# adaLN rows by plain fp32 products in four column groups, with a new order of units and fillers

### What is the reference?

```python
def trunk_layer(x, cvec, lp, layer, ctx):
    mod = (jax.nn.silu(cvec) @ lp['ada_w'] + lp['ada_b']).reshape(*cvec.shape[:-1], 1, 6, D_MODEL)
    sh1, sc1, g1, sh2, sc2, g2 = (mod[..., i, :] for i in range(6))
    y, new_ctx = mixer(rms_norm(x, lp['norm1_g']) * (1 + sc1) + sh1, lp, layer, ctx)
    x = x + g1 * y
    h = rms_norm(x, lp['norm2_g']) * (1 + sc2) + sh2
    if layer % 2 == 0:
        f = swiglu(h, lp['ffn_w1'], lp['ffn_w3'], lp['ffn_w2'])
    else:
        f = moe_swiglu(h, lp['moe_router'], lp['moe_w1'], lp['moe_w3'], lp['moe_w2'])
    return x + g2 * f, new_ctx
```

### What was edited?

- An adaLN tile is no longer split. TensorE multiplies the raw fp32 tile as it arrived with a stationary operand of 32 columns (`sil32`, two of them in use), and each of the four pieces of a tile goes to its own 32 partitions of the PSUM bank, so to its own group of 32 columns of the array.
- The four partial rows lie in four groups of partitions. The copy out takes all 128 partitions, and the product that turns the rows to columns also sums them. Units that stay rows (the gates g1, g2) now get that second product too, 512 wide. The bias is no longer added by a product: it comes in by rows turned once at the start and an addition on VectorE, or for the gates as one more row of the product that spreads them.
- The norm scales x by its rstd on VectorE and transposes the result, in place of a product with a diagonal.
- The splits skip the adaLN tiles, and run up to four tiles ahead of the tile in use as the `hi` slots allow. The copy of a full unit out of PSUM is issued ahead of the next splits, the turned columns' behind them.
- Units, fillers, and the places of three branch products (`PRODUCT_AT`; before at `b_up0`, `b_up1` and `a_n0`) are laid out anew. The number of units and of bytes stays.

The diff, cut to its core (old lists of `mixer_units` and `FILL` left out; PE, ACT and DVE follow the same lists):

```diff
+ORDER = ('D C B c0 m4 c1 Q m5 K V *c d0 m6 d1 m7 b0 *d b1 m8 *b a0 m9 a1 m11 n2 n0 m10 n1 n3 *a', 'B C D c0 V K c1 Q *c m4 d0 m5 d1 b0 *d m6 b1 m7 *b a0 a1 m9 m10 m8 m11 *a')
...
-ADA_EARLY = 6
-ADA_SHARE = ((0, 0.5, 0.7), (0.26, 0.48, 0.54))
...
+WHOLE = {FIRST[_u] + _i for _u in ADA_ROW for _i in range(2)}
+SPLIT = [_t for _t in range(FIRST["ffn", 1]) if _t not in WHOLE]
...
+def tile_before(t):
+    n = split_no(t)
+    return t - HI if t >= FIRST["ffn", 1] else SPLIT[n - HI] if n >= HI else None
...
+def splits_ahead(at, t):
+    out = []
+    for w in range(at, t + 4):
+        if w in WHOLE:
+            continue
+        old = tile_before(w)
+        if old is not None and old >= t:
+            break
+        out.append(w)
+    return out
...
+PRODUCT_AT = [{"b_T0": 2, "b_up1": 3, "a_n0": 1}, {"b_up0": 2, "b_up1": 3, "a_n0": 1}]
+BR_LO = {3: 2, 2: 4, 1: 6, 0: 8}
...
-        ada_hl = place("ada_hl", [P, 4 * KT + P], F32R)
-        ada_h0 = place("ada_h0", [P, 4 * KT + P], F32R)
+        sil32 = place("sil32", [P, KT, 32])
+        adabc = place("adabc", [P, L, 48])
...
+                if c // 2 in (2, 5):
+                    r = 32 * ((c // 2 == 5) * 2 + c % 2)
+                    act.copy(grow[r:r + G, lu, :], B[r:r + G, 2 * (n % 2) + 1, :]).then_inc(S["unit_out"], 2)
+                    return
...
-                    row = B[0:4, 2 * (n % 2), :]
-                    if c // 2 in (2, 5):
-                        r = 32 * ((c // 2 == 5) * 2 + c % 2)
-                        act.copy(grow[r:r + 4, lu, :], row).then_inc(S["unit_out"], 2)
-                    else:
-                        act.copy(adarow[64:68, :], row).then_inc(S["ada_row"], 1)
+                    act.copy(adarow[:], B[:, 2 * (n % 2), :]).then_inc(S["ada_row"], 1)
...
-                    split_to(t + HI)
+                    if first:
+                        evac_pending()
+                    split_ahead(t)
+                    if not first:
+                        cols_pending()
+                    if last:
+                        full[0] = u
...
+            for i, c in enumerate((4, 5, 10, 11)):
+                act.dma_start(grow[32 * i + G:32 * i + G + 1, :, :],
+                              T["ada_b"][:, 512 * c:512 * c + 512].unsqueeze(0)).then_inc(S["adab_in"], 16)
...
-                    split_to(HI)
                     prelude = Units(PRELUDE)
-                    run(prelude.take(2))
+                    rows_only(prelude.take(3))
+                    act.wait_ge(S["cols_psum"], 2)
+                    act.copy(colp[:], X[:, 3, 0:82 * L].rearrange("p (l n) -> p l n", l=L))
+                    act.copy(adabc[:], X[:, 3, 82 * L:130 * L].rearrange("p (l n) -> p l n", l=L)).then_inc(
+                        S["cols_sb"], 1)
+                    rows_only(prelude.take(1))
                     for g in range(G):
                         norm_sums(g)
-                    run(prelude.take(1))
-                    act.wait_ge(S["cols_psum"], 2)
-                    act.copy(colp[:], X[:, 3, 0:82 * L].rearrange("p (l n) -> p l n", l=L)).then_inc(S["cols_sb"], 1)
-                    run(prelude.take(5))
-                    split_to(8 + HI)
-                    finish_units()
+                    rows_only(prelude.take(4))
+                    evac_pending()
+                    split_to(8 + 1)
+                    cols_pending()
...
-                dve.tensor_scalar(diag[:, g, :], ident, rstd[:, g:g + 1], None, ALU.mult).then_inc(S["diag_ready"], 1)
+                dve.tensor_scalar(xsq[:, g, :], x[:, g, :], rstd[:, g:g + 1], None, ALU.mult).then_inc(S["xn_ready"], 1)
...
+                both = modcol[:, l, 2 * which:2 * which + 2, :, :].rearrange("p s k g -> p (s k) g")
+                chain(dve.tensor_tensor(both, both, bc(adabc[:, l, 24 * which:24 * which + 16], G), ALU.add))
...
-                    pe.wait_ge(S["diag_ready"], i + g + 1)
+                    pe.wait_ge(S["xn_ready"], i + g + 1)
                     for k in range(4):
                         kk = 4 * (q // 2) + k
-                        ins = pe.matmul(x_bank(q)[:, k * P:(k + 1) * P], x[:, g, kk * P:(kk + 1) * P], diag[:, g, :],
-                                        start=True, stop=True)
+                        ins = pe.transpose(x_bank(q)[:, k * P:(k + 1) * P], xsq[:, g, kk * P:(kk + 1) * P], ident)
...
-                bank = B[:, 2 * (n % 2), :]
-                if first:
-                    pe.matmul(bank, tab[32 * lu:32 * lu + 12, C_SELB + 4 * c:C_SELB + 4 * c + P],
-                              adarow[32 * lu:32 * lu + 12, :], start=True, stop=False)
-                wait_tile(t)
-                wh, wl = parts(t, 4, 512)
+                pe.wait_ge(RAW_IN[t % RAW], 16 * (t // RAW + 1))
+                w = raw[:, t % RAW, :].rearrange("p (k n) -> p k n", n=512)
                 for k in range(4):
-                    kk = 4 * (4 * (not first) + k)
-                    pe.matmul(bank, ada_hl[:, kk:kk + P], wh[:, k, :], start=False, stop=False)
-                    ins = pe.matmul(bank, ada_h0[:, kk:kk + P], wl[:, k, :], start=False, stop=(last and k == 3))
+                    ins = pe.matmul(B[32 * k:32 * k + 32, 2 * (n % 2), :], sil32[:, 4 * (not first) + k, :], w[:, k, :],
+                                    start=first, stop=last)
                 tile_done(ins)
...
+                if u in ADA_ROW:
+                    n, c = NUMBER[u], u[2]
+                    pe.wait_ge(S["ada_row"], ADA_ROW[u])
+                    if c // 2 in (2, 5):
+                        r = 32 * ((c // 2 == 5) * 2 + c % 2)
+                        ins = pe.matmul(B[r:r + G, 2 * (n % 2) + 1, :], tab[:, C_SEL:C_SEL + G], adarow[:], start=True,
+                                        stop=True)
+                    else:
+                        for q in range(4):
+                            ins = pe.matmul(B[:, 2 * (n % 2) + 1, 2 * q:2 * q + 2], adarow[:, q * P:(q + 1) * P],
+                                            tab[:, C_SEL:C_SEL + G], start=True, stop=True)
                     ins.then_inc(S["ada_cols"], 1)
...
                 def fill(step):
+                    if step in PRODUCT_AT[l]:
+                        branch_product(PRODUCT_AT[l][step])
                     run(units.take(FILL[step][l]))
```

More of the change, by code:

```diff
@@ L63, with mixer_units @@
 N_OUT = 4
[L66 to L73, removed]
-    return out
-def mixer_units(l):
-    if l == 0:
-        ada = [("ada", 0, c) for c in range(4, 12)] + [("ada", 1, c) for c in range(ADA_EARLY)]
-    else:
[L81 to L91, removed]
-ADA_EARLY = 6
-ADA_SHARE = ((0, 0.5, 0.7), (0.26, 0.48, 0.54))
+ORDER = ('D C B c0 m4 c1 Q m5 K V *c d0 m6 d1 m7 b0 *d b1 m8 *b a0 m9 a1 m11 n2 n0 m10 n1 n3 *a', 'B C D c0 V K c1 Q *c m4 d0 m5 d1 b0 *d m6 b1 m7 *b a0 a1 m9 m10 m8 m11 *a')
+def mixer_units(l):
+    out = []
+    for name in ORDER[l].split():
+        kind, c = name[0], name[1:]
+        if kind in "mn":
+            out.append(("ada", l + (kind == "n"), int(c)))
+        elif kind == "*":
+            out.append(("br", l, "abcd".index(c)))
+        elif kind in "CDBQKV":
+            out.append(("in", l, "CDBQKV".index(kind)))
+        else:
+            out.append(("gate", l, 2 * BR_ORDER.index("abcd".index(kind)) + int(c)))
+    return out
 PRELUDE = [("ada", 0, c) for c in range(4)]
@@ L141, in t_ffn, with split_no, hi_of, splits @@
     return FIRST["ffn", l]
-ADA_COLS = {}
+ADA_ROW = {}
 for _u in sorted(NUMBER, key=NUMBER.get):
-    if _u[0] == "ada" and _u[2] // 2 not in (2, 5):
-        ADA_COLS[_u] = len(ADA_COLS) + 1
+    if _u[0] == "ada":
+        ADA_ROW[_u] = len(ADA_ROW) + 1
+WHOLE = {FIRST[_u] + _i for _u in ADA_ROW for _i in range(2)}
+SPLIT = [_t for _t in range(FIRST["ffn", 1]) if _t not in WHOLE]
+def split_no(t):
+    return t - sum(w < t for w in WHOLE)
+def hi_of(t):
+    return split_no(t) % HI
+def tile_before(t):
+    n = split_no(t)
+    return t - HI if t >= FIRST["ffn", 1] else SPLIT[n - HI] if n >= HI else None
+def splits(at, t):
+    return [w for w in range(at, t) if w not in WHOLE]
+def splits_ahead(at, t):
+    out = []
+    for w in range(at, t + 4):
[6 more added lines that the diff above has]
+    return out
+def first_in(l):
+    return next(u for u in mixer_units(l) if u[0] == "in")
 def last_unit(l, b):
@@ L178 @@
 FILL = {
-    "c_in": (2, 2), "c_glu": (3, 2), "d_pd": (1, 0), "c_conv": (7, 7), "c_ln": (2, 1), "c_op": (4, 2),
[4 rows of a table removed]
-}
+    "c_in": (4, 5),
+    "c_glu": (1, 1),
+    "d_pd": (5, 5),
+    "c_conv": (3, 3),
+    "c_ln": (2, 1),
+    "c_op": (0, 0),
+    "b_z0": (2, 1),
+    "b_zT0": (1, 0),
+    "b_up0": (2, 1),
+    "b_T0": (0, 1),
+    "b_sm0": (1, 1),
+    "b_pT0": (1, 1),
+    "b_o0": (2, 1),
+    "b_z1": (1, 3),
+    "b_zT1": (3, 1),
+    "b_up1": (0, 1),
+    "b_T1": (0, 0),
+    "b_sm1": (1, 2),
+    "b_pT1": (2, 1),
+    "b_o1": (0, 0),
+    "a_n0": (0, 0),
+    "a_T0": (0, 0),
+    "a_sm0": (2, 2),
+    "a_wT0": (1, 0),
```

(109 more changed lines are left out.)

34 lines of the change are left out of this document (10 added, 24 removed), and 4 rows, old and new, of the table FILL.

### What does the profiler show before the change?

One profiled execution on the slowest core, in us unless ns is written; L12 is line 12 of the kernel. 1 busy time (PEld: TensorE's weight loads), 2 busy tenths in 40 slices (PEclk: granted clock), 3 DMA queues, 4 the chain that ended last, 5 costly groups with the idle time before them and its releaser, 6 DMA issues.

```text
span 2020.9 us, 22905 instructions
## 1 busy us (share of the span) xinstructions
PE 1874.7 (93%) x8579; PEld 1512.7 (75%) x8579; DVE 1473.4 (73%) x1128; ACT 1193.3 (59%) x1072; POOL 143.8 (7%) x177
## 2 busy tenths in 40 slices
PE   6999988789998898878799999999999999999996
PEld 4877676668887676656688888888888888888885
DVE  4776767554546855555588888988889888888885
ACT  5546556344435354443476777767777677776773
POOL 2340010200002500100000000000000000000000
PEclk9999999889999999979699999999999999999998
DMA  9556666435554464435199999999999999999993
GB/s 314 179 173 208 232 237 208 136 128 185 178 176 140 154 210 156 136 117 172 46 348 342 358 364 349 349 342 357 361 352 346 342 360 361 345 355 342 359 358 142
DMA packets 227624, 521.31 MB, mean 258 GB/s; under 512 B 8820, under 2 KB 15368, under 8 KB 227568
## 3 DMA queue, kind: packets, MB, share of 16 engines
q1 hardware_dynamic: 224640, 513.70, 73.0%
q0 software_dynamic: 2672, 6.72, 1.3%
q10 hardware_dynamic: 256, 0.13, 0.0%
HBM read 518.26 MB, written 2.26 MB: 258 GB/s over the span
## 4 chain that ended last, share of the span: by engine, by line
PE 79%; DVE 12%; ACT 4%; issue 2%; POOL 1%; DMA 1%; SPq 0%; DVEq 0%; ACTq 0%; POOLq 0%
PE B L1653 17%; PE B L1655 17%; PE B L1654 17%; PE X L1653 5%; PE X L1655 5%; PE X L1654 5%; DVE lo L1083 4%; DVE conv L1240 2%; PE B L2045 2%; ACT hi L671 2%; PE B L1723 2%; PE B L1724 1%; PE X L1695 1%; PE X L2088 1%; DVE yacc L1587 1%
## 5 line engine op out<-in xcount | busy, mean ns | idle before, releaser
L1083 DVE TENSOR_TENSOR lo<-raw,hi 128x2048 fp32r<-128x2048 f32 x491 | 1112.2, 2283 | 263.6 <-ACT hi L671 261.3
L671 ACT CAST hi<-raw 128x2048 fp32r<-128x2048 f32 x491 | 932.7, 1904 | 509.8 <-PE B L1655 382.7
L1653 PE MATMUL B<-hi,xg_hi 128*128 128x512 f32 x896 | 358.7, 400 | 7.4 <-DVE lo L1083 6.6
L1655 PE MATMUL B<-hi,xg_lo 128*128 128x512 f32 x896 | 350.2, 391 | 0.0
L1654 PE MATMUL B<-lo,xg_hi 128*128 128x512 f32 x896 | 350.1, 391 | 0.0
L1653 PE MATMUL B<-hi,hT_hi 128*128 128x512 f32 (+2 forms) x704 | 277.0, 393 | 16.3 <-DVE lo L1083 12.8
L1654 PE MATMUL B<-lo,hT_hi 128*128 128x512 f32 (+2 forms) x704 | 271.0, 385 | 0.0
L1655 PE MATMUL B<-hi,hT_lo 128*128 128x512 f32 (+2 forms) x704 | 270.6, 384 | 0.0
L1653 PEld LDWEIGHTS B<-hi,xg_hi 128*128 128x128 f32 x896 | 168.6, 188 | 54.9 <-DVE lo L1083 22.4
L1655 PEld LDWEIGHTS B<-hi,xg_lo 128*128 128x128 f32 x896 | 168.6, 188 | 36.1
L1654 PEld LDWEIGHTS B<-lo,xg_hi 128*128 128x128 f32 x896 | 168.9, 189 | 32.6
(11 more groups left out here) (319 smaller groups left out, 1742.8 us busy)
## 6 DMA issues: line engine op xcount, KB each, us to landing
raw<-in_moe_w SPq DMA_DIRECT2D x336, 1024.0 KB, 5.2
raw<-in_ada_w SPq DMA_DIRECT2D x48, 1024.0 KB, 5.2
raw<-in_w_in SPq DMA_DIRECT2D x48, 1024.0 KB, 5.1
raw<-in_ffn_w SPq DMA_DIRECT2D x33, 1024.0 KB, 5.1
raw<-in_w_out SPq DMA_DIRECT2D x8, 1024.0 KB, 5.0
raw<-in_a_w_o SPq DMA_DIRECT2D x4, 1024.0 KB, 5.0
raw<-in_w_in SPq DMA_DIRECT2D x4, 832.0 KB, 4.7
raw<-in_w_in SPq DMA_DIRECT2D x4, 512.0 KB, 6.9
```

Of the source, the lines that this page charges most:

```text
L671: act.copy(hi[:, h, 0:n], raw[:, s, 0:n]).then_inc(S["hi_ready"], 1)
L1083: dve.tensor_tensor(lo[:, s, 0:n], raw[:, s, 0:n], hi[:, h, 0:n].bitcast(F32), ALU.subtract).then_inc(S["lo_ready"], 1)
L1653: pe.matmul(out, s_hi, w_hi, start=start, stop=False)
L1655: return pe.matmul(out, s_lo, w_hi, start=False, stop=stop)
```

### How long did it take before?

| what | value |
|---|---|
| time, median of 3 runs | 2023.84 us (2023.51 to 2024.33) |
| the profiled execution's own time | 2022.77 us |
| its span in the trace | 2020.9 us |
| TensorE matmul busy (PE) | 1874.7 us, 93% |
| VectorE busy (DVE) | 1473.4 us, 73% |
| ScalarE busy (ACT) | 1193.3 us, 59% |
| GpSimd busy (POOL) | 143.8 us, 7% |
| chain of waits that ended last | PE 79%, DVE 12%, ACT 4% |
| granted TensorE clock, mean | 0.962 of full |
| moved from and to HBM | 521.31 MB, 258 GB/s over the span |

### Faster or slower?

Faster: a run takes 4.2% less time than it did.

The kernel after takes 1938.03 us (median of 4 runs, 1933.3 to 1940.7) against 2023.67 us before (2022.33 to 2024.33) on the same chip: ratio 0.9575, 95% interval 0.9564 to 0.9587, so 85.6 us less.

A forecast was written before the change was run, and what follows sets the result against it. TensorE was taken to bound the touched stages, DMA the prelude. 125 (adaLN) + 6 (norm) - 16 (prelude) - 25 (waits) = 90 us gave 1934 us, taken as 1928 for waits that may close; range 1885 to 1972.

The forecast's parts named there:

- the missing splits: VectorE and ScalarE lose 48 splits each; freed splits and the new layout may close waits, 1934 us taken as 1928.
- Column groups overlap: adaLN products on TensorE: four column groups run at once, so a tile counts 1.2 us, 58 us in all.
- What TensorE saves: adaLN work on TensorE, with bias products and turns, falls from 210 us to 85: 125 us less.
- Waits were taken with the wrong sign: In the mixers, with less filler, part of the gain turns into waits: 25 us given back.
- The norm and the prelude: Norm's transposes save about 10 us against 4 us longer scaling; in the DMA-paced prelude perhaps 12 of 28 us count.
- The other side: adaLN products: four groups do not overlap, 192 products cost 230 us, kernel 2075 us; slower by over 0.2% given 0.04.

### Why was the prediction right, and where it was wrong?

The prediction was 1928 us, 1885 to 1972; the kernel takes 1938.0 against 2023.7. The size came out, but two of the terms under it did not hold, and that their errors nearly cancelled was luck. For the two mixers (all between the prelude and the merged branches of each layer, the dense channel mixer aside) it took 97 us off TensorE's products (125 in all, less 28 in the prelude) and gave 25 back as waits. Measured there were 64.4 us less busy time of TensorE, and 16.2 us less idle time in place of 25 more.

- **The main cause.** Two savings that need each other: TensorE's adaLN products became cheaper, and ScalarE and VectorE no longer split the 48 adaLN tiles (copying a hi part at 1.9 us each, subtracting to a lo part at 2.3 us each), with a layout that uses both. With those splits put back, and TensorE's work left as after, the kernel took 2032.1 us: 94 us more, as much as the whole gain. With the splits left out but the adaLN products made full-width, TensorE was busy 1900.7 us, 26 more than before; that kernel took 2005.6 us, 18 less than before and 68 more than after. The skipped splits did not close waits that stood in the kernel before: TensorE waited 16.4 us for VectorE's `lo` before and 15.9 after. They kept the shorter products from turning into such waits, which came to 88 us with the splits put back. In steps: letting the splits of the other tiles run only three tiles ahead in place of four cost 48 us (1985.7 us, 52 us of waits for `lo`); ScalarE's copies of the adaLN tiles, which hold the splits to three as well, brought it to 2000.8; VectorE's subtractions to 2032.1. The prediction counted the missing splits as help, and gave them 6 us together with the layout. What the norm and the bias products bring by themselves was not measured, nor the cheap products with the splits in the old layout.
- **Column groups overlap.** The prediction took this from the pooling products, which use two groups and took 0.14 us each against 0.35 at full width. It holds for four groups: two tiles behind each other took 1.92 us at the full clock, 0.96 a tile, and 7.11 us when the same products were made full-width, a factor of 3.7. The Trainium skill, page "TensorE: Matmul & The Clock Gate", section "Why this matters for your kernels", gives 2.38 times for three such tiles of 512 columns. This trace agrees that such groups run at once, and shows 3.7 times for four in fp32. The prediction's 1.2 us a tile, 58 us in all, came close to the 60.5 measured, but as a mean of two things: 46.4 us for the 40 tiles of the mixers, 1.16 each, and 14.1 for the eight of the prelude, 1.8 each, where the granted clock was 0.72.
- **What TensorE saves was over-sized.** The prediction had 210 us of adaLN work before, 85 after, so 125 us less. The 85 measured 89.6. The 210 added the durations of records that overlap: the products of before start 0.233 us apart at the full clock while their records last 0.39. A tile was 1.9 us and not 3.4. At the full clock, and by starts, the 20 units in the mixers come to about 108 us before (40 tiles at 1.86, 20 bias products at 1.05, 12.6 for turns) and about 61 after (40 tiles at 0.96, 12.9 for turns, 9.5 for the gates' products): some 47 us less, an estimate, against the 97 that the prediction took there. The rest of the 64.4 us by which TensorE's busy time fell there is not taken apart; the overlap of the records and the clock are in it. The Trainium skill, page "Perfetto Trace Analysis", section "Tensor Engine Instruction (MATMUL, LD_WEIGHTS)", says that the profiler estimates the end of a matmul and does not observe it; this trace agrees, with starts 0.233 us apart and durations of 0.39.
- **Waits were taken with the wrong sign.** The prediction gave back 25 us, as less filler would leave waits bare. In after the idle time of the mixers fell instead, from 70.5 to 54.3 us. The worry itself was sound for the old layout: the kernel after, with the old order, fillers and product places, has 102.3 us of idle time there and takes 2008.0 us, a gain of 17 in place of 86. The new layout alone, in the kernel before, took 2036.4 us, 12 more. Neither half carries the change.
- **The norm and the prelude.** The prediction took 6 us net for the norm's transposes and 12 us for the prelude. The prelude ended 9.0 us sooner, at a DMA share of 0.98, which fits a stretch paced by DMA. But 8 of the 9 us hang on the splits and not on TensorE's products: with the splits put back and the same products it took 54.1 us, against 46.1 after and 55.1 before, at a DMA share of 0.90. The norm's products fell from 22.5 to 15.4 us, while TensorE's waits ahead of them rose from 17.1 to 19.2: some 5 us net.
- **The other side** (groups that do not overlap, 2075 us) was over-priced: the kernel with full-width products took 2005.6 us. Its 192 products cost 180.0 us and not 230, and the longer tiles covered waits: idle time in the mixers was 31.1 us, in after 54.3.

### What carries over to other kernels?

Work taken off the busiest engine is worth what its feeders let through: here TensorE's savings gave 4 us while the splits stayed, no clear gain, and with those savings in place the splits left out on two engines that were only 73% and 59% busy gave 94. Waits that stand in the trace before do not show this: they were 16 us, and the price came up only once TensorE was faster. Where an in-order engine both prepares tiles and does the small steps of a chain, count how many tiles are ready when it enters the chain; one tile more was worth 48 us. When the work per filler changes, the filler counts and the order have to be laid out again, and are judged only together with the new work.

### What did the hardware show that I had not expected?

- Waits cost twice. With the same TensorE instructions, the granted clock of the mixers was 0.96 and 0.97 in after and 0.90 and 0.89 with all splits back. TensorE's busy time over the whole span grew from 1798.8 to 1824.4 us with it. Of the two levels, 1.2 and 2.4 GHz, the lower one is seen behind such a wait: with the splits three tiles ahead, TensorE stood idle for 6.96 us; the filler tile ahead of that had a granted clock of 1.00 and records of 0.39 us, and the 2.6 us behind it a granted clock of 0.50, with records of 0.79 and then 0.63 us.
- Four plain fp32 products in four column groups (0.96 us a tile) beat eight fp32r products at full width (1.9 us), while four plain ones at full width (3.6 us) lose to them, all at the full clock.
